# The four group norms of y computed at once, with factors spread by one-hot products

**Profiler page.** One profiled execution on the slowest core, in us unless ns is written; L12 is line 12 of the kernel. 1 busy time (PEld: TensorE's weight loads), 2 busy tenths in 40 slices (PEclk: granted clock), 3 DMA queues, 4 the chain that ended last, 5 costly groups with the idle time before them and its releaser, 6 DMA issues.

```text
span 772.6 us, 12374 instructions
## 1 busy us (share of the span) xinstructions
PE 731.8 (95%) x4469; PEld 501.9 (65%) x4469; DVE 377.3 (49%) x959; ACT 290.5 (38%) x678; POOL 98.6 (13%) x169
## 2 busy tenths in 40 slices
PE   3899999999999989999999999999999999999986
PEld 3475687778785667888877888887634344434433
DVE  1364337777774087587999311112513244324423
ACT  3221157656774224668885001012522122212201
POOL 4331021122110113430110000000010000000000
PEclk9999999999999999999999999999999999999998
DMA  9996374969775621349999697467999999999991
GB/s 314 331 346 223 119 203 153 341 218 323 256 280 185 207 61 58 117 139 375 370 313 325 231 377 238 148 263 294 339 420 422 416 421 422 417 421 421 417 380 60
DMA packets 88650, 219.48 MB, mean 284 GB/s; under 512 B 11990, under 2 KB 55598, under 8 KB 75145
## 3 DMA queue, kind: packets, MB, share of 16 engines
q1 hardware_dynamic: 73360, 181.71, 64.3%
q0 software_dynamic: 7840, 31.67, 12.0%
q10 hardware_dynamic: 7384, 5.25, 2.2%
HBM read 207.07 MB, written 13.22 MB: 285 GB/s over the span
## 4 chain that ended last, share of the span: by engine, by line
PE 70%; DVE 8%; DMA 8%; ACT 6%; issue 4%; SPq 1%; ACTq 1%; POOLq 1%; POOL 0%; DVEq 0%
PE bank L1770 16%; PE bank L2103 13%; PE bank L2011 8%; PE bank L2128 6%; PE bank L2019 4%; PE bank L1680 3%; PE bank L1763 3%; PE bank L1993 3%; DMA conv_out<-in_w_mod 3%; DMA arena<-in_w_up 3%; PE bank L2155 2%; PE bank L1720 2%; DMA arena<-in_state_ssm 2%; DVE arena L1466 2%; DVE arena L1470 1%
## 5 line engine op out<-in xcount | busy, mean ns | idle before, releaser
L1770 PE MATMUL bank<-h_normed,weight_ring 128*128 128x264 f32 x1024 | 237.4, 388 | 1.7 <-ACT conv_work L1088 1.7
L1770 PEld LDWEIGHTS bank<-h_normed,weight_ring 128*128 128x128 f32 x1024 | 191.2, 190 | 36.9 <-issue 4.2
L2103 PE MATMUL bank<-arena,h_normed 128*64 128x512 f32 x136 | 60.3, 594 | 0.0
L2011 PE MATMUL bank<-y_T,weight_ring 128*128 128x264 f32 x256 | 59.0, 394 | 0.4 <-DVE y_T L1503 0.4
L2011 PEld LDWEIGHTS bank<-y_T,weight_ring 128*128 128x128 f32 x256 | 49.6, 195 | 9.2 <-issue 0.5
L1587 DVE TENSOR_TENSOR arena<-arena,bank 128x512 f32<-128x512 f32 x8 | 8.4, 1053 | 85.4 <-PE bank L2103 85.4
L1680 PE MATMUL bank<-identity,arena 128*128 128x128 f32 (+5 forms) x218 | 30.5, 280 | 13.7 <-ACT arena L904 9.3
L1080 ACT ACTIVATE arena<-conv_out,early_small 128x128 f32<-128x128 f32 x128 | 38.3, 387 | 10.8 <-DVE arena L1466 10.2
L2128 PE MATMUL bank<-arena 128*64 128x512 f32 x88 | 39.2, 595 | 0.0
L873 POOL DMA_INDIRECT h_normed<-h_scratch,token_rows x7 | 7.1, 1020 | 250.3 <-DVE token_rows L1554 135.1
L1390 DVE SCALAR_TENSOR_TENSOR conv_work<-conv_work,conv_out 128x288 f32<-128x288 f32 x72 | 37.6, 522 | 2.5
(11 more groups left out here) (403 smaller groups left out, 1224.2 us busy)
## 6 DMA issues: line engine op xcount, KB each, us to landing
weight_ring<-in_w_in SPq DMA_DIRECT2D x36, 1024.0 KB, 6.4
weight_ring<-in_w_mod SPq DMA_DIRECT2D x22, 1024.0 KB, 9.7
arena<-in_w_down SPq DMA_DIRECT2D x11, 1024.0 KB, 23.7
arena<-in_w_gate SPq DMA_DIRECT2D x10, 1024.0 KB, 13.7
weight_ring<-in_w_down SPq DMA_DIRECT2D x10, 1024.0 KB, 14.6
weight_ring<-in_w_up SPq DMA_DIRECT2D x9, 1024.0 KB, 24.9
arena<-in_state_ssm POOLq DMA_DIRECT2D x8, 1024.0 KB, 12.0
out_ssm_sample<-arena POOLq DMA_DIRECT2D x8, 1024.0 KB, 8.8
```

Source lines behind the costliest of these rows:

```text
L1770: ins = mm(ps[:, 0:T], w, hT[:, c, :], start=c == 0, stop=c == KD - 1)
L2011: ins = mm(ps[:, 0:T], w, yT[:, c, :], start=c == 0, stop=c == NXB - 1)
L2103: ins = mm(banks[i][BLK * e:BLK * e + BLK, :], xg[:, 4 * h + c, BLK * e:BLK * e + BLK], ws[e][c], start=h == 0 and c == 0, stop=h == 1 and ...
```

**Timings so far.**

| | us |
|---|---|
| median of 3 runs | 774.88 (772.01 to 775.16) |
| span of the profiled execution | 772.6 |
| TensorE busy, whole span | 731.8 (95%) |
| VectorE busy, whole span | 377.3 (49%) |
| ScalarE busy, whole span | 290.5 (38%) |
| TensorE / VectorE busy in 360 to 400 us | 40.0 / 39.6 of 40 |
| TensorE / VectorE busy in 400 to 420 us | 16.7 / 19.2 of 20 |

**Computes.**

```python
y = y.reshape(b, l, D_INNER) * jax.nn.silu(z)                    # D_INNER = 2048
yg = y.reshape(b, l, SSM_GROUPS, D_INNER // SSM_GROUPS)          # 4 groups of 512
yg = yg * lax.rsqrt(jnp.mean(yg * yg, axis=-1, keepdims=True) + EPS)
y = yg.reshape(b, l, D_INNER) * w['g_ssm']
...
m = jax.nn.sigmoid(ga) * (o_att @ w['w_pa']) + jax.nn.sigmoid(gb) * (y_ssm @ w['w_pb'])
x = x + gt1 * (m @ w['w_o'])
```

**Modification.** The sums of squares of the four groups go into four column groups of one bank: group g's sum lies on partitions 32g to 32g+31 (products with 32 columns of ones). One root and one reciprocal then serve all groups. A new job `yb` for each group spreads its factor to 128 partitions with a one-hot product (one row of the identity as the stationary side) into a bank, from which VectorE's four scalings read it directly. The single `yp` stands after the first gate product, the four `yb` after the ninth. For the samples the multiplication by the gain is moved from behind the root to the job `ys`, the four multiplications by the factors become one, and a one-element root behind the last sigmoid is added.

```diff
--- before.py
+++ after.py
@@ -280,8 +280,8 @@
             jobs += [("y", a, 6), ("y", a, 7)]
         jobs += [("fs", i) for i in range(4)]
         merge = [("g", i) for i in range(16)] + [("pa", i) for i in range(8)]
-        for g in range(SG):
-            merge.insert(1 + 3 * g, ("yp", g))
+        merge[9:9] = [("yb", g) for g in range(SG)]
+        merge.insert(1, ("yp",))
         for i, j in enumerate(merge):
             if i % 2 == 0 and i // 2 < NS:
                 jobs += [("ssm", i // 2)]
@@ -1084,8 +1084,10 @@
                     if j[1] == 8:
                         act.wait_ge(o_fs, 64)
                     release(act, fn(gT[:, j[1], :], ps[:, 0:T], ACT.Sigmoid), j)
+                    if j[1] == 15:
+                        fn(rs[:, 3, 0:1], epsc[:], ACT.Sqrt)
                 elif k == "yp":
-                    release(act, fn(rs[:, j[1], 0:NP], ps[:, 0:NP], ACT.Sqrt, bias=epsc[:], scale=SG / DI), j)
+                    release(act, fn(rs[:, 0, 0:NP], ps[:, 0:NP], ACT.Sqrt, bias=epsc[:], scale=SG / DI), j)
                 elif k == "yn":
                     release(act, fn(sm2[:, 32:64], ps[:, 0:32], ACT.Sqrt, bias=epsc[:], scale=SG / DI), j)
                 elif k == "shr":
@@ -1484,24 +1486,22 @@
                     link(v.tensor_tensor(xdt, ys, ys, ALU.mult))
                     link(v.tensor_reduce(sm2[:, 0:32].rearrange("p (g b) -> p g b", g=SG),
                                          xdt.rearrange("p (g c) b -> p g b c", g=SG), AX.X, ALU.add), y_sq)
+                    link(v.tensor_tensor(ys, ys, vec[:, 64:64 + NXB].unsqueeze(2).to_broadcast([128, NXB, NS]), ALU.mult))
                 elif k == "yp":
-                    g = j[1]
                     read_out(dve, j)
-                    link(v.reciprocal(rs[:, g, 0:NP], rs[:, g, 0:NP]))
+                    link(v.reciprocal(rs[:, 0, 0:NP], rs[:, 0, 0:NP]), y_ready)
+                elif k == "yb":
+                    ps, g = filled(dve, j), j[1]
                     for c in range(4 * g, 4 * g + 4):
-                        ins = v.scalar_tensor_tensor(yT[:, c, 0:NP], yT[:, c, 0:NP], vec[:, 64 + c:65 + c], rs[:, g, 0:NP],
+                        ins = v.scalar_tensor_tensor(yT[:, c, 0:NP], yT[:, c, 0:NP], vec[:, 64 + c:65 + c], ps[:, 0:NP],
                                                      ALU.mult, ALU.mult)
-                    link(ins, y_ready)
+                    release(dve, ins, j)
                 elif k == "yn":
                     read_out(dve, j)
                     link(v.reciprocal(sm2[:, 32:64], sm2[:, 32:64]))
-                    link(v.tensor_tensor(yT[:, :, NP:T], yT[:, :, NP:T],
-                                         vec[:, 64:64 + NXB].unsqueeze(2).to_broadcast([128, NXB, NS]), ALU.mult))
-                    for g in range(SG):
-                        y4 = yT[:, 4 * g:4 * g + 4, NP:T]
-                        r4 = sm2[:, 32 + NS * g:40 + NS * g].unsqueeze(1).to_broadcast([128, 4, NS])
-                        ins = v.tensor_tensor(y4, y4, r4, ALU.mult)
-                    link(ins, y_ready)
+                    y4 = yT[:, :, NP:T].rearrange("p (g c) b -> p g c b", g=SG)
+                    r4 = sm2[:, 32:64].rearrange("p (g b) -> p g b", g=SG).unsqueeze(2).to_broadcast([128, SG, 4, NS])
+                    link(v.tensor_tensor(y4, y4, r4, ALU.mult), y_ready)
                 elif k == "pa":
                     ps, i = filled(dve, j), j[1]
                     read_out(dve, ("g", i))
@@ -1993,10 +1993,16 @@
                         ins = mm(ps[:, 0:T], w, attT[:, c, :],
                                  start=c == 0, stop=c == KD - 1)
                 elif k == "yp":
+                    pe.wait_ge(yp_sq, 2 * SG)
                     for q in range(2):
-                        b = 2 * j[1] + q
-                        pe.wait_ge(yp_sq, b + 1)
-                        ins = mm(ps[:, 0:NP], onesf[:], u[:, 2 * b, 0:NP], start=q == 0, stop=q == 1)
+                        for g in range(SG):
+                            ins = mm(ps[32 * g:32 * g + 32, 0:NP], onesf[:, 0:32], u[:, 4 * g + 2 * q, 0:NP], start=q == 0,
+                                     stop=q == 1, tile_position=(0, 32 * g))
+                elif k == "yb":
+                    pe.wait_ge(y_ready, 1)
+                    r = slice(32 * j[1], 32 * j[1] + 32)
+                    ins = mm(ps[:, 0:NP], ident[r, r.start:r.start + 1].to_broadcast([32, 128]), rs[r, 0, 0:NP], start=True,
+                             stop=True, tile_position=(r.start, 0))
                 elif k == "yn":
                     pe.wait_ge(y_sq, 1)
                     ins = mm(ps[:, 0:32], onesf[:], sm2[:, 0:32], start=True, stop=True)
@@ -2006,7 +2012,9 @@
                         landed(s)
                     for c in range(NXB):
                         if i == 0 and c == 0:
-                            pe.wait_ge(y_ready, SG + 1)
+                            for g in range(SG):
+                                read_out(pe, ("yb", g))
+                            pe.wait_ge(y_ready, 2)
                         w = slot(("pb", i // 2, c // KD))[:, c % KD, 128 * (i % 2):128 * (i % 2) + 128]
                         ins = mm(ps[:, 0:T], w, yT[:, c, :], start=c == 0, stop=c == NXB - 1)
                 elif k == "o":
```

**Forecast.** TensorE and VectorE were taken as nearly full, with bank release deciding. New waits less old waits and saved work, walked through job by job, ended the w_pa products 5 to 9 us later: 781.5 us, range 777 to 786.

**After the run.** The edit cost 1.2% of the run time.

| | before | changed |
|---|---|---|
| median, us | 774.66 (772.01 to 776.77, 6 runs) | 785.38 (780.83 to 788.24, 6 runs) |
| span of the profiled execution, us | 772.6 | 783.6 |
| ratio | | 1.0123, 95% interval 1.0099 to 1.0147 |
| TensorE busy, us | 731.8 | 735.7 |
| VectorE busy, us | 377.3 | 371.6 |

What follows compares the result with a forecast made beforehand.

Steps and rivals of the forecast that it cites:

- the main wait: At the thirteenth gate product TensorE waits 6 to 12 us for the first factor bank, read behind VectorE's state step.
- The arithmetic of the wait: At the thirteenth gate product: TensorE near 396, first factor bank free at 402 to 408; 2.5 to 8.5 us gained.
- The single terms of the forecast: Waits of 6 to 12 and 3 to 4 us, less old waits 3.3, work 1.3 and norm 0.4 us.
- the one-hot products: Four products added on TensorE, some 0.45 us each by the gate products' pace, 1.8 us together.
- the second wait: At the fifteenth and sixteenth gate products TensorE waits 3 to 4 us more for the banks of groups 2 and 3.
- The step that failed: Behind the w_pa products everything hangs on TensorE, so their delay of 5 to 9 us reaches the end.
- The other side: Rival at the factor banks: states land early enough, waits shrink to 3.3 us, about 773 us; chance of faster 0.07.

**Why the prediction was right, and what its steps got wrong.**

The change computes four group norms at once and spreads the factors into four PSUM banks that VectorE reads. The prediction was 1% slower, 781.5 us (777 to 786); measured 785.38 against 774.66 us, 1.23% slower. The direction and the main wait were forecast for the right reason. The size was not quite: 6.6 us were forecast and 10.7 came, and the time lies 0.6 us inside the upper bound of the range, which was wide enough for a cost that the forecast did not have.

- **The main cause, as forecast: TensorE waits for factor banks that VectorE reads only behind state steps** (the updates of the samples' Mamba states). The changed trace has 10.7 us of it (9.27 ahead of the thirteenth gate product, 1.42 ahead of the fifteenth) where the old one had 3.3 us of waits for ScalarE. With the same operations and the factor jobs behind the last gate product instead of behind the ninth, the kernel took 773.84 us, level with the old one (ratio 0.9988, 0.9965 to 1.0011); two state steps move along with the jobs there. With nothing changed but VectorE's reads put ahead of two state steps it took 778.46 us, ratio 1.0057 (1.0037 to 1.0078) against 1.0123 (1.0099 to 1.0147).
- **The arithmetic of the wait held.** The forecast had TensorE at the thirteenth product near 396 and the bank free at 402 to 408. The changed execution ran 2.62 us late before it came to the change; without that, the figures are 396.1 and 405.4. The state step of sample 5 began 5.2 us earlier than before, not the 8.5 us that VectorE had been relieved of. The states took back the rest, as the forecast had allowed for (2.5 to 8.5 us): the store of the state whose place it takes ended at 386.2 us, its own load went from 386.78 to 398.16, and the step began at 399.23. The first w_pb product came 7.1 us later, counted from the first gate product; 5 to 9 had been given for the end of the w_pa products, which came 7.6 us later. The single terms of the forecast add up to 4 to 11 us; 5 to 9 came from walking through the jobs.
- **Mis-sized: the one-hot products.** Given 1.8 us for four, they took 0.71: each uses 32 rows of the array, and they overlapped, as each of their eight records lasted 0.37 to 0.48 us. The Trainium skill, "TensorEngine Tiling (Array Packing)", section "Theoretical Speedup", gives up to 4 times for a dimension of at most 32. The trace agrees: against two products at full width in 1.03 us, the four one-hot products in 0.71 us are nearly three for the time of one, and the eight column sums in 1.07 us nearly four.
- **Mis-sized: the second wait.** Given 3 to 4 us, it was 1.42. TensorE stood idle from 398.7 us; from 401 to 411 us the granted clock was 0.50 to 0.51, which is the level of 1.2 GHz, and from 413 us it was 1.00, that of 2.4 GHz. The 32 records behind the first wait took 9.01 us instead of 7.39, and TensorE came later to a read whose time VectorE sets. With the first wait filled by products the clock stayed at 1.00 and the second wait was 3.04 us, in the forecast's 3 to 4, at 785.89 us in all. So the forecast lacked the low clock, and the low clock there cost nothing; what counts is the later of the two arrivals. The page "TensorE: Matmul & The Clock Gate" of the Trainium skill, section "What's actually happening", has an idle array fall to 1.2 GHz; the trace agrees that it fell behind the idle time, and shows beside it that a fallen clock is not always a term of the sum, as TensorE waited again behind it.
- **The step that failed: that behind the change nothing but the delay would pass to the end.** One banked job more turned the rotation by one for all later jobs and put the router's ranks into bank 5, into which three products with unused results, ahead of the expert gather, write. They wait 1.05 us for VectorE, and the 32 records of the gather took 5.36 us instead of 3.84. The old kernel with only its rotation turned, so that the ranks lie in bank 5, took 776.57 us against 774.02 (ratio 1.0033, 1.0012 to 1.0054): about 2.6 us. That, beside the 7.1 us of the stage, is what the forecast of 6.6 us for the whole lacked.
- **The other side** (states land early enough, the waits shrink to their old size, 773 us) was not what this order did, but it is what the same work does in another order: 773.84 us.

The sum: 7.1 us from order and banks in the stage itself and 2.4 to 2.6 us from the ranks' bank are 9.5 to 9.7 of the 10.7 us between the medians. The rest, about 1 us, has no cause shown; single runs scatter from 780.83 to 788.24 us.

What stays open: whether the new form, with the factor jobs behind the last gate product and the ranks back in bank 4, is a gain. It took 772.74 us, ratio 0.9985 (0.9970 to 1.0000).

**What to carry to other kernels.**

When a value moves from SBUF into a PSUM bank, the consumer's place in its own engine's order becomes the producer's problem: find what stands ahead of the read in that engine's queue, and what that waits for in its turn (here a state load of 11.4 us), and count how many jobs later the bank is needed again. Put such a read where nothing long stands ahead of it, or the job where no one needs its bank soon; here one number in the job list was worth 11.5 us (785.38 against 773.84). And a job added to or taken from a rotation of banks shifts every bank behind it: compare the bank of each late job before and after, above all where a program names banks by number.

**What the runs showed of the hardware.**

- A dip of the granted clock was not paid for where another engine set TensorE's next start: between two waits for VectorE, 1.6 us of it (9.01 against 7.39 us for 32 records) vanished into the second wait, 1.42 us against 3.04.
- Short waits can be followed by a low clock too, but not each time. Behind the wait of 1.05 us at the gather, 32 records took 5.36 us in the changed kernel, 5.37 in the old one with the ranks moved, 5.05 with the factor reads moved ahead and 4.98 with the first wait filled, but 3.74 with the factor jobs behind the last gate product. Behind the wait of 0.40 us ahead of w_pb, the old kernel took 30.34 us for 128 records, and with its banks turned 28.72. Single executions can therefore differ by some 1.6 us at each such place. That this is much of the scatter between runs of one kernel is likely, not shown.
- In fp32, products on 32 rows or on 32 columns of the array overlapped: against two full-size products of 256 columns in 1.03 us, eight sums on 32 columns each took 1.07 us, nearly four for the time of one, and four one-hot products on 32 rows each took 0.71 us, nearly three for one.
- VectorE's scaling of a 128 x 256 fp32 block took the same with the factor in PSUM as in SBUF: a median of 0.474 us in the changed kernel, 0.480 before.
